# The first mixer's values, rotary rotation and rotary tables moved into neighbouring stages

## What was changed

The stage `ab_v` is gone. Its work becomes `ValuesByRows`, which other stages call: the gates' block issues the four late loads, splits chunks 0 to 3 in full (and the high part of chunk 4) and multiplies chunks 0 to 3; the scores' block handles the rest at levels 1 to 4 and copies the sums out at level 6. The arithmetic per chunk is as before. The rotation becomes `Rope`; for the first mixer its matmuls stand first on TensorE in the gates' block, and its three VectorE operations between low parts 1 and 2. The rotary tables become `RopeTables`, called in the first conditioning product: its two loads are issued behind the one of `vectors` and ahead of the first weights, its VectorE chain stands ahead of the first products. In the gates the small exponential stands ahead of the two sigmoids instead of behind them. `rope` stays for the second block.

```diff
+class ValuesByRows:
+    BESIDE_GATES, LOADS = 4, False
+    BESIDE_SCORES = {1: 1, 2: 1, 3: 1, 4: 1}
+    SPLIT_HI, SPLIT_LO = {1: (5,), 2: (6,), 3: (7,)}, {1: (4,), 2: (5,), 3: (6,), 4: (7,)}
+    def __init__(self, nc, st, name, ahead, n, xt, dst):
+        self.nc, self.ahead, self.n, self.xt, self.dst = nc, ahead, n, xt, dst
+        self.tiles = dst.shape[1]
+        self.hi, self.lo = st.sb(name + "_hi", [P, 4, n], F32R), st.sb(name + "_lo", [P, 4, n], F32R)
+        self.acc = st.ps(name + "_acc", [P, self.tiles, 2, 512])
+        self.s_hi, self.s_lo, self.s_used = (st.sem(f"{name}_{k}") for k in ("hi", "lo", "used"))
+        self.piece = 0
+    def load(self, sp):
+        for k in range(4, KD):
+            self.ahead.fetch(sp, k, k % 4, self.s_lo)
+    def split_hi(self, act, k):
+        act.wait_ge(self.ahead.s_loaded[k % 4], 16 * (k // 4 + 1))
+        if k >= 4:
+            act.wait_ge(self.s_used, k - 3)
+        self.nc.scalar.activation(self.hi[:, k % 4, :], self.ahead.raw[:, k % 4, :], ACT.Copy).then_inc(self.s_hi, 1)
+    def split_lo(self, dve, k):
+        dve.wait_ge(self.s_hi, k + 1)
+        self.nc.vector.tensor_tensor(self.lo[:, k % 4, :], self.ahead.raw[:, k % 4, :], self.hi[:, k % 4, :].bitcast(F32),
+                                     ALU.subtract).then_inc(self.s_lo, 1)
+    def multiply(self, pe, count):
+        half = self.n // 2
+        for k in range(self.piece, self.piece + count):
+            pe.wait_ge(self.s_lo, k + 1)
+            for i in range(self.tiles):
+                for g in range(2):
+                    cols = slice(g * half, (g + 1) * half)
+                    ins = products(self.nc, self.acc[:, i, g, 0:half], part(self.xt, slice(None), k, slice(i * P, (i + 1) * P)),
+                                   (self.hi[:, k % 4, cols], self.lo[:, k % 4, cols]), start=(k == 0), stop=(k == KD - 1))
+            ins.then_inc(self.s_used, 1)
+        self.piece += count
+    def take(self, act):
+        half = self.n // 2
+        act.wait_ge(self.s_used, KD)
+        for i in range(self.tiles):
+            for g in range(2):
+                self.nc.scalar.activation(self.dst[:, i, g * half:(g + 1) * half], self.acc[:, i, g, 0:half], ACT.Copy)
+    def tensor(self, pe, n):
+        self.multiply(pe, self.BESIDE_SCORES.get(n, 0))
+    def vector(self, dve, n):
+        for k in self.SPLIT_LO.get(n, ()):
+            self.split_lo(dve, k)
+    def scalar(self, act, n):
+        for k in self.SPLIT_HI.get(n, ()):
+            self.split_hi(act, k)
+        if n == 6:
+            self.take(act)
...
-def modulation(nc, name, sources, weights, bias, mods, ident, vectors=None, later=(), hosted=None):
+def modulation(nc, name, sources, weights, bias, mods, ident, vectors=None, later=(), hosted=None, tables=None):
...
+        if tables:
+            tables = RopeTables(nc, st, "tables", *tables)
...
                 if vectors:
                     sp.dma_start(*vectors).then_inc(s_vectors, 16)
+                if tables:
+                    tables.sync(sp)
                 for f in range(groups - done):
...
                     nc.scalar.activation(silu, c, ACT.Silu).then_inc(s_silu, 1)
+                if tables:
+                    tables.scalar(act)
                 for g in range(groups):
                     act.wait_ge(s_joined, g + 1)
...
                     nc.vector.memset(pick[:, j, j:j + 1], 1.0).then_inc(s_pick, 1)
+                if tables:
+                    tables.vector(dve)
                 dve.wait_ge(s_silu, 1)
...
-            if side:
+            if side and side.LOADS:
                 @block.sync
                 def _(sp):
                     side.sync(sp)
...
+class Rope:
+    def __init__(self, nc, st, name, qk, perm_t, cos, sin):
+        self.nc, self.qk, self.perm_t, self.cos, self.sin, self.chunks = nc, qk, perm_t, cos, sin, qk.shape[1]
+        self.acc = st.ps(name + "_acc", [P, self.chunks + 1, T])
+        self.turned = st.sb(name + "_turned", [P, self.chunks, T])
+        self.s_perm, self.s_turned, self.s_cos = (st.sem(f"{name}_{k}") for k in ("perm", "turned", "cos"))
+    def tensor(self, pe):
+        for c in range(self.chunks):
+            self.nc.tensor.matmul(self.acc[:, c, :], self.perm_t, self.qk[:, c, :], start=True, stop=True).then_inc(self.s_perm, 1)
+    def vector(self, dve):
+        nc, qk, chunks = self.nc, self.qk, self.chunks
+        dve.wait_ge(self.s_perm, chunks)
+        nc.vector.tensor_tensor(self.turned[:], self.acc[:, 0:chunks, :], over(self.sin, chunks), ALU.mult).then_inc(self.s_turned, 1)
+        nc.vector.tensor_tensor(qk, qk, over(self.cos, chunks), ALU.mult).then_inc(self.s_cos, 1)
+        dve.wait_ge(self.s_turned, 1)
+        dve.wait_ge(self.s_cos, 1)
+        nc.vector.tensor_tensor(qk, qk, self.turned[:], ALU.add)
...
+class RopeTables:
+    def __init__(self, nc, st, name, loads, cos, sin):
+        self.nc, self.loads, self.cos, self.sin = nc, loads, cos, sin
+        self.positions, self.inv_freq = st.sb(name + "_positions", [P, T], I32), st.sb(name + "_inv_freq", [P, 1])
+        self.pos, self.ang, self.turns, self.cosine = (st.sb(f"{name}_{k}", [P, T]) for k in ("pos", "ang", "turns", "cosine"))
+        self.s_loaded, self.s_step = st.sem(name + "_loaded"), st.sem(name + "_step")
+    def sync(self, sp):
+        for dst, src in zip((self.positions, self.inv_freq), self.loads):
+            sp.dma_start(dst[:], src).then_inc(self.s_loaded, 16)
+    def vector(self, dve):
+        nc, step = self.nc, Steps(dve, self.s_step)
+        ang, turns, cosine = self.ang, self.turns, self.cosine
+        dve.wait_ge(self.s_loaded, 32)
+        step.link(nc.vector.tensor_copy(self.pos[:], self.positions[:]))
+        step.link(nc.vector.tensor_scalar(ang[:], self.pos[:], self.inv_freq[:], None, ALU.mult))
+        step.link(nc.vector.tensor_scalar(turns[:], ang[:], float(0.5 / np.pi), ROUND, ALU.mult, ALU.add))
+        step.link(nc.vector.tensor_scalar(turns[:], turns[:], ROUND, None, ALU.subtract))
+        for part in (EVEN_PI_1, EVEN_PI_2, EVEN_PI_3):
+            step.link(nc.vector.scalar_tensor_tensor(ang[:], turns[:], -float(part), ang[:], ALU.mult, ALU.add))
+        step.link(nc.vector.tensor_scalar(cosine[:], ang[:], float(np.pi / 2), None, ALU.add))
+        step.link(nc.vector.tensor_scalar(turns[:], cosine[:], float(np.pi), float(-2 * np.pi), ALU.is_gt, ALU.mult))
+        step.link(nc.vector.tensor_tensor(cosine[:], cosine[:], turns[:], ALU.add))
+        for a in (ang, cosine):
+            step.link(nc.vector.tensor_scalar(a[:], a[:], 3.1415925, -3.1415925, ALU.min, ALU.max))
+    def scalar(self, act):
+        act.wait_ge(self.s_step, 12)
+        self.nc.scalar.activation(self.sin, self.ang[:], ACT.Sin)
+        self.nc.scalar.activation(self.cos, self.cosine[:], ACT.Sin)
 
 
...
-        modulation(nc, "mod0", sources, d["ada_w"][0], ada_b(0), mods, con("ident"), vectors, later)
+        modulation(nc, "mod0", sources, d["ada_w"][0], ada_b(0), mods, con("ident"), vectors, later,
+                   tables=((d["positions"], d["inv_freq"]), cos_sin[:, 0, :], cos_sin[:, 1, :]))
...
-def hgrn_gates(nc, name, f, k, g, lb_raw):
+def hgrn_gates(nc, name, f, k, g, lb_raw, side, turning):
 
 
     with Stage(nc, name) as st:
         share, lb, rest = st.sb("share", [P, H]), st.sb("lb", [P, H]), st.sb("rest", [P, H])
         s_step, s_sig, s_exp, s_clamped = st.sem("step"), st.sem("sig"), st.sem("exp"), st.sem("clamped")
+        turn = Rope(nc, st, "rope", *turning)
         with nc.Block() as block:
+            @block.sync
+            def _(sp):
+                side.load(sp)
+
+            @block.tensor
+            def _(pe):
+                turn.tensor(pe)
+                side.multiply(pe, side.BESIDE_GATES)
+
             @block.scalar
             def _(act):
+                side.split_hi(act, 0)
+                act.wait_ge(s_step, 1)
+                nc.scalar.activation(share[:], share[:], ACT.Exp).then_inc(s_exp, 1)
                 nc.scalar.activation(k, f, ACT.Sigmoid, scale=-1.0).then_inc(s_sig, 1)
                 act.wait_ge(s_sig, 1)
                 nc.scalar.activation(f, f, ACT.Sigmoid).then_inc(s_sig, 1)
-                act.wait_ge(s_step, 1)
-                nc.scalar.activation(share[:], share[:], ACT.Exp).then_inc(s_exp, 1)
+                for n in range(1, 5):
+                    side.split_hi(act, n)
                 act.wait_ge(s_clamped, 1)
                 nc.scalar.activation(g, f, ACT.Ln)
 
@@ -2422,22 +2531,26 @@
                 step.link(nc.vector.tensor_tensor(share[:], share[:], lb[:], ALU.mult))
                 step.link(nc.vector.tensor_tensor(lb[:], share[:], share[:], ALU.subtract))
                 step.link(nc.vector.tensor_scalar(rest[:], lb[:], -1.0, 1.0, ALU.mult, ALU.add))
+                side.split_lo(dve, 0)
                 dve.wait_ge(s_sig, 2)
                 for h in range(H):
```

(43 more changed lines are left out.)

1 line of the change is left out of this document (added).

## What the kernel has to compute

```python
...
def _rope(x, cos, sin):
    half = ROPE_DIM // 2
    x1 = x[..., :half].astype(F32)
    x2 = x[..., half:ROPE_DIM].astype(F32)
    r1 = x1 * cos - x2 * sin
    r2 = x2 * cos + x1 * sin
    return jnp.concatenate([r1.astype(x.dtype), r2.astype(x.dtype), x[..., ROPE_DIM:]], -1)

def _hgrn2(q, fz, i, lb):
    ...
    f = lb + (1.0 - lb) * jax.nn.sigmoid(fzf)
    logf = jnp.log(f)
    k = (1.0 - lb) * jax.nn.sigmoid(-fzf)
    ...
        att = jnp.einsum('bhtk,bhsk,bhtsk->bhts', qb, kb, decay)
        o = o_inter + jnp.einsum('bhts,bhsv->bhtv', att, vb)
    ...

def _even_mixer(h, w_in, w_out, lb, norm_g, sinks, cos, sin):
    Bn, T, _ = h.shape
    z = h @ w_in
    ...
    aq, af, ai, ag, bq, bk, bv = jnp.split(z, idx, axis=-1)
    oa = _hgrn2(aq.reshape(Bn, T, A_HEADS, A_DK), af.reshape(Bn, T, A_HEADS, A_DK),
                ai.reshape(Bn, T, A_HEADS, A_DV), lb.reshape(A_HEADS, A_DK))
    oa = oa * lax.rsqrt(jnp.mean(oa * oa, -1, keepdims=True) + RMS_EPS) * norm_g
    oa = oa.reshape(Bn, T, A_WIDTH).astype(h.dtype) * jax.nn.silu(ag)
    q = _rope(bq.reshape(Bn, T, B_Q_HEADS, B_HEAD_DIM), cos, sin)
    k = _rope(bk.reshape(Bn, T, B_KV_HEADS, B_HEAD_DIM), cos, sin)
    v = bv.reshape(Bn, T, B_KV_HEADS, B_HEAD_DIM)
    ob = _swa(q, k, v, sinks).astype(h.dtype)
    return jnp.concatenate([oa, ob], axis=-1) @ w_out

def first_block(...):
    ...
    inv_freq = ROPE_THETA ** (-jnp.arange(0, ROPE_DIM, 2, dtype=F32) / ROPE_DIM)
    ang = positions.astype(F32)[..., None] * inv_freq
    cos = jnp.cos(ang)[:, :, None, :]
    sin = jnp.sin(ang)[:, :, None, :]
    c_act = jax.nn.silu(c)
    for l in range(DEPTH):
        mod = c_act @ ada_w[l] + ada_b[l]
        ...
            y = _even_mixer(h, ab_w_in[e], ab_w_out[e], lower_bounds[e], hgrn_norm_g[e],
                            attn_sinks[e], cos, sin)
        ...
```

## Where the time went without the edit

| What | us |
|---|---|
| Median of 3 runs (lowest to highest) | 3891.91 (3891.34 to 3898.37) |
| The profiled execution: its own time, its span | 3894.67, 3892.5 |
| Busy in the span: PE, DVE, ACT, POOL | 2976.8, 2294.5, 1011.4, 970.2 |

### Its profile

How to read it: one execution, slowest core, us unless ns; L and a number is a source line. 1 busy time by engine, 2 the same in 40 slices (tenths; PEclk the granted TensorE clock), 3 DMA queues, 4 the chain that set the end, 5 groups by cost and what they waited for, 6 DMA issues and landing times. The chain is left out here.

```text
span 3892.5 us, 35724 instructions
## 1 busy us (share of the span) xinstructions
PE 2976.8 (76%) x11860; PEld 1788.8 (46%) x11860; DVE 2294.5 (59%) x4982; ACT 1011.4 (26%) x2417; POOL 970.2 (25%) x874
## 2 busy tenths in 40 slices
PE   6758978998978778887777777777687666777776
PEld 1758977956756642332322322222266562223223
DVE  4567867865264686446655855555447578555554
ACT  1334524414243411111211111111243331111112
POOL 0000000000000223444444544444100035444441
PEclk9879989998889898999999999999988878999999
DMA  8505634662101239999999999999530129999996
GB/s 314 192 32 183 235 134 166 219 230 92 47 1 65 71 128 408 423 422 422 422 421 421 421 421 422 421 422 422 214 112 11 65 76 409 421 421 421 422 422 256
DMA packets 172243, 1053.67 MB, mean 271 GB/s; under 512 B 18956, under 2 KB 22668, under 8 KB 65216
## 3 DMA queue, kind: packets, MB, share of 16 engines
q0 software_dynamic: 119808, 838.91, 52.4%
q1 hardware_dynamic: 52288, 213.00, 15.3%
HBM read 1050.79 MB, written 1.05 MB: 270 GB/s over the span
## 5 line engine op out<-in xcount | busy, mean ns | idle before, releaser
L2310 PE MATMUL peer_fetch_summed<-peer_fetch_raw,peer_fetch_diag 128*128 128x512 f32 x3072 | 1439.3, 614 | 500.4 <-ACT peer_fetch_diag L2249 500.3
L2205 DVE CUSTOM_DVE_ANT_0 peer_fetch_raw<-peer_fetch_raw,peer_rows 128x1024 f32<-128x1024 f32 x768 | 940.1, 1225 | 842.1 <-DMA peer_fetch_raw<-in_peer_uv,peer_fetch_experts 841.5
L2310 PEld LDWEIGHTS peer_fetch_summed<-peer_fetch_raw,peer_fetch_diag 128*128 128x128 f32 x3072 | 565.5, 193 | 1364.6 <-ACT peer_fetch_diag L2249 777.0
L2115 POOL DMA_INDIRECT peer_fetch_raw<-in_peer_uv,peer_fetch_experts x768 | 858.6, 1118 | 1178.6 <-PE peer_fetch_summed L2310 1055.1
L2240 ACT ACTIVATE peer_fetch_gelu<-peer_fetch_score 128x2 f32<-128x2 f32 x384 | 78.1, 203 | 1616.6 <-DVE peer_fetch_score L2205 1616.6
L2249 ACT ACTIVATE peer_fetch_diag<-all_constants,peer_fetch_gelu 128x128 f32<-128x128 f32 x768 | 260.0, 386 | 0.1
L2030 POOL TENSOR_TENSOR peer_keys_lo<-peer_pick_wq_raw,peer_keys_hi 128x256 fp32r<-128x256 f32 x8 | 5.6, 730 | 868.7 <-ACT peer_keys_hi L1994 868.7
L120 PE MATMUL ffn_up_acc<-first_h_hi,ffn_up_hi 128*128 128x256 f32 x704 | 200.0, 284 | 27.6 <-DVE ffn_up_lo L1054 27.6
L120 PE MATMUL ffn_up_acc<-first_h_lo,ffn_up_hi 128*128 128x256 f32 x704 | 199.6, 284 | 0.0
L120 PE MATMUL ffn_up_acc<-first_h_hi,ffn_up_lo 128*128 128x256 f32 x704 | 199.6, 283 | 0.0
L807 POOL DMA_DIRECT2D first_h<-in_ada_w x48 | 25.6, 535 | 496.4 <-DVE first_kept L823 215.3
(11 more groups left out here) (561 smaller groups left out, 4762.7 us busy)
## 6 DMA issues: line engine op xcount, KB each, us to landing
in_up_raw<-in_w_up SPq DMA_DIRECT2D x88, 512.0 KB, 4.3
mod_weights<-in_ada_w SPq DMA_DIRECT2D x24, 1024.0 KB, 8.2
first_h<-in_ada_w POOLq DMA_DIRECT2D x48, 512.0 KB, 5.1
peer_fetch_next_raw<-in_w_mod SPq DMA_DIRECT2D x24, 1024.0 KB, 8.9
ffn_down_raw<-in_w_down SPq DMA_DIRECT2D x32, 704.0 KB, 6.6
peer_pick_wq_raw<-in_peer_wq SPq DMA_DIRECT2D x32, 512.0 KB, 3.3
peer_fetch_raw<-in_peer_uv,peer_fetch_experts POOLq DMA_INDIRECT x768, 18.7
in_in_raw<-in_ab_w_in SPq DMA_DIRECT2D x17, 512.0 KB, 5.5
```

The lines of the kernel that those rows point to most:

```text
L2115: nc.gpsimd.indirect_dma_start(raw[:, n % ring].rearrange("p c d -> p (c d)"), None, uv_rows, bass.IndirectOffsetOnAxis(index[:, i, e:e + ...
L2205: nc.vector.tensor_tensor_reduce(raw[:, n % ring, 0, :], raw[:, n % ring, 0, :], rows[:, i, :], 1.0, 0.0, ALU.mult, ALU.add, score[:, i, e ...
L2310: ins = nc.tensor.matmul(summed[:, i % 2, half, :], diag[:, n % dring, :], raw[:, n % ring, 1, half * 512:(half + 1) * 512], start=(e == 0 ...
```

## On the chip

Faster: a run takes 0.64% less time than it did.

| | us |
|---|---|
| Change, median of 4 runs (lowest to highest) | 3869.55 (3866.09 to 3870.99) |
| Before, median of 4 runs beside them | 3892.68 (3891.34 to 3898.37) |
| Ratio, 95% interval | 0.9936 (0.9919 to 0.9954): 0.6% faster |

This one makes -24.9 us of 3892, where the two medians differ by 23.1 us.

The account below looks back on a forecast made before the run. Stages in series, each bound by its slowest engine: 32.2 us removed less 9.5, 3.3 and 1 gives 18.4 us, plus perhaps half a microsecond in the attention; 3891.9 - 19 = 3873 us, between 3866 and 3881.

Parts of the forecast that it names:

- The mechanism: Around the change: stages run one after another, each ending in a barrier, so each costs what its slowest engine takes.
- the sum: Whole change: 32.2 us removed, less 9.5 for gates, 3.3 for scores and 1 for conditioning product, gives 18.4 us.
- the 1 us for the table work in the conditioning product: DMA-bound conditioning product: two issues ahead of the first weights cost about 1 us; table arithmetic falls in the weights' wait.
- the reason given for a shorter attention: Attention: may gain half a microsecond, as TensorE comes to it from work instead of from a pause.
- The time removed: Values stage, 17.8 us, plus tables, rotation and one handover between norm and attention, 14.4 us; together 32.2 us.
- The gates were to grow by 9.5 us: Gates: 7.0 us of VectorE work behind the clamp, then about two chunks of value matmuls; stage ends near 20 us.
- two chunks at 3.5 us in all, or 5.3 with a low clock: End of gates: TensorE still owes about two value chunks, 1.75 us each, 3.5 in all, half more at low clock.
- The scores were to grow by 3.3 us: Scores: VectorE works without a gap, so four low parts at 0.83 us add 3.3; matmuls and ScalarE's splits fit idle time.
- The prediction's way to a slower kernel: Table chain stalls the weight ring, half-clock value matmuls delay masked copies, some 5 us each; about 3888 us; slower 0.02.
- the 3901 us beside it: Whole kernel: a slower result would need a further change in a later stage, near 3901 us; slower 0.02.
- The attention was to gain half a microsecond: Attention: may get half a microsecond shorter, added to the 18.4 us sum.

## Afterwards

### Why the prediction was right

The change took the time from 3892.68 to 3869.55 us, and in a second comparison from 3892.41 to 3872.95; 3873 was forecast, with 3866 to 3881 as the range. The cause: three stretches that stood alone in a chain of stages, 17.7 to 19.3 us for the values and 14.7 to 14.9 us for the rotary tables and the rotation, went away as stages, and their work costs 12 to 14 us where it now stands, 10 to 11 us in the gates and 2.5 us in the scores. The mechanism was right. The saving was forecast at 18.9 us and came out at 24.9 and 19.5 us (by the ratios 0.9936 and 0.9950), so the sum was on the low side of both. One term, the 1 us for the table work in the conditioning product, isn't shown, and the reason given for a shorter attention isn't either. With the values moved alone the kernel took 3882.65 us (ratio 0.9971 to the kernel before, -11.3 us), with tables and rotation moved and the values kept 3881.02 us (ratio 0.9967, -12.8 us), and with the tables alone 3886.60 us (ratio 0.9984, -6.2 us); each of the two halves gives about half of the whole, and together they give -24.1 us.

Point by point:

- The time removed was put at 17.8 + 14.4 = 32.2 us. The trace of the change shows the gates behind the projection at once and the attention 0.44 us behind the norm. The values took 17.74 us in one execution of the kernel before and 19.27 us in another, tables, rotation and handovers 14.73 and 14.87 us.
- The gates were to grow by 9.5 us and grew by 9.9 and 11.2 us (10.57 and 10.59 to 20.45 and 21.78). The chain was as forecast. Behind the clamp (the last VectorE operation of the gates proper) come a low part (of one of the 8 chunks of the values' weights), the rotation and two low parts, then value matmuls with nothing else left to do. VectorE waits for these 4.9 us in one execution and 6.3 us in the other, where two chunks at 3.5 us in all, or 5.3 with a low clock, were put. With the rotation put behind the low parts these matmuls ran beside it, and the stage took 17.37 us; there TensorE's last value matmul ended at 173.0 us and the rotation at 171.7, so TensorE is its limit. With the values alone moved the stage took 17.24 us, without any rotation in it. An estimate of 14.5 us made for that kernel, after the result of the whole change was known, counted one chunk of matmuls behind the low parts and no half clock, where three chunks queue, as each takes TensorE 1.76 us at the full clock and VectorE's part of it 0.8 us.
- The scores were to grow by 3.3 us and grew by 2.6 and 2.5 us. The four low parts of 0.82 us start 0.73 us apart from the next operation, so that four cost 2.9 us, and the first wait for ScalarE's exponentials fell from 1.72 to 1.36 us. The prediction's way to a slower kernel, value matmuls at the half clock that hold back the masked copies of the scores, didn't occur: VectorE waits for TensorE at none of them in either execution, only 0.93 us at the last copy of the second, and there the second execution of the kernel before waits 0.95 us too. (The total given for that way, 3888 us, is some 3 us more than its terms add up to, and nothing adds up to the 3901 us beside it.)
- The conditioning product was to cost 1 us, for issuing two small loads ahead of its weights. The issues took 0.93 us, but its first product starts at 8.9 to 9.5 us in the five executions with the tables moved and at 6.5 to 7.3 us in the three without, 2.4 us later in the mean. Between 3.5 and 4.5 us the DMA engines moved 40 to 146 GB/s there against 410 to 426 GB/s, so the weights lose time in this slow stretch of transfers and not to the two issues alone; what slows it isn't shown. The table arithmetic held nothing back: in the first profile of the change VectorE was through with it at 10.1 us and then waited 1.85 us for weights. What is left of this later on can't be told: the projection's first matmul starts at 94.4 us in the mean of the five (92.4 to 95.6) and at 93.2 us in that of the three (92.0 to 94.2), and the stage behind the projection at 156.5 us (154.8 to 157.7) and 156.6 us (154.9 to 158.5). So this step was mis-sized at its start, and its 1 us in the total is neither shown nor excluded.
- The attention was to gain half a microsecond and gained 3.1 us in one pair of executions and 1.0 us in the other, at a granted clock of 0.79 and 0.72 instead of 0.66 in both. That it is shorter where TensorE's clock is higher holds in all eight profiles: 29.1 and 29.2 us at 0.79, 30.7 to 31.2 us at 0.72, 32.2 us at 0.66. The prediction's reason, that TensorE comes to it from work instead of from a pause, isn't borne out: with the values alone moved the rotation's stage and its pause still stood ahead of the attention, which took 29.2 us at 0.79, and with tables and rotation moved and the values kept the pause was gone and it took 30.7 us at 0.72. Why the clock differs stays open, and the gain is no shown effect of the change; the forecast of a gain came true partly by luck.
- The norm, the stage behind the scores, which the sum left out, took 9.74 us in one execution of before, at a granted clock of 0.93, and 12.54 in the other, at 0.64; with the change 12.07 and 12.64 us. In the four other kernels it took 11.9 to 13.0 us, so the 9.74 us are the exception, and the difference of the first pair isn't a cost of the change.

The strongest rival explanation, which came up with the result, was that the start of the kernel, paced by DMA, had become shorter, since the first profile of the change had the gates start 3.65 us ahead of the values of before. A second profile of each kernel turned this round, 157.71 against 156.48 us, and with the values alone moved, without any change to the loads ahead of it, that start lay at 154.86 us. From there to the attention's end the change saves 20.4 and 20.9 us in the two pairs (15.4 and 25.9 with the pairs crossed, 20.6 in the mean), beside 19.5 and 24.9 us in the totals. The 28.5 us between the spans of the first two profiles are these 20.4, the 3.65 ahead, and 4.5 us behind the attention, where the instructions are the same. That last part stays open: the second pair has 5.0 us there, of the same sign. The stretch from the attention's end to the end of the kernel takes 3602.9 to 3608.0 us in the five executions with the tables moved and 3607.9 to 3610.9 us in the three without, shorter where TensorE was busy for less time in it (2777.9 us in the shortest, 2791.8 in one of the two longest). No run here shows whether that is the change's or the executions' own.

TensorE runs the value matmuls of 320 columns 0.267 us apart at the half clock, 1.2 GHz, and 0.147 us apart at the full one. The Trainium skill, page "TensorE: Matmul & The Clock Gate", section "Part 1: The HAM clock gate (the "warmup" mystery)", has matmuls at 1.2 GHz start N columns over 1.2 GHz apart and at 2.4 GHz N over 2.4 GHz plus some 2.5 ns, which makes 266.7 and 135.8 ns as estimates from that page; the trace agrees at the half clock, and at the full clock it shows 11 ns more, and the measurement decides. The same section calls the throttled state the default and activity what releases it; the trace agrees in that in both executions of the change the clock fell after a pause of 3.70 us in the gates, and came back while chunks 2 and 3 ran without one.

### What to carry to other kernels

Work that stands alone in a chain of stages can go beside another stage, but it is free only as far as it falls into a wait of each engine that it uses: write down, engine by engine, what is queued behind the host stage's last result, in the rates of both engines (here 0.8 us a chunk on VectorE and 1.76 us on TensorE), since the slower consumer's whole queue is what remains. Put the producer's pieces for the other engine ahead of work that feeds nobody in the stage (3 to 4 us of the gates here, in one profile, and not told apart in the total). A difference of 3 us in a kernel of 3.9 ms is read from single stages, beside the granted clock of each and in more than one profile, not from one span: one pair of spans here said 28.5 us where the stages say 20.4, and the same stages of one kernel differ by 5 us between two executions. When small loads go ahead of large ones, count what their transfers take and not only their issues (2.4 us against 0.93 at the first product here, though at the projection's end neither could be told from the spread).

### What the runs showed of the hardware

The same stage of the same kernel, with the same VectorE and ScalarE work, took 9.74 us in one execution and 12.54 us in the next, at a granted TensorE clock of 0.93 and 0.64: TensorE was busy in it for 4.17 and 6.97 us, so its busy time grew by the 2.8 us that the stage did. The issue of the small load of inv_freq took 0.91 us between other loads and 0.42 us at the kernel's start. A table load of ScalarE took 1.28 us and the next activation began 0.02 us behind it, at 156.86 after a load that began at 155.56. The Trainium skill, page "ScalarE: Activation LUTs", section "What ACT_TABLE_LOAD costs", adds a drain of 1.38 us to each; the copy ahead of this load ended at 155.55 us, so no such drain is seen in these gates, and the measurement decides.
